# Encoder layer on eight cores: the next tile's projections placed behind the up-projection, with three key/value slots, input loads on another queue and fixed bank turns

## The chip, the cores and the metric

The program runs on the 8 cores of one Trainium2 chip, one sequence per core; the cores exchange nothing. The metric is the device time of the slowest core in microseconds. Three runs of the kernel before took 3011.19, 3140.6 and 3153.34 us, median 3140.6 us; the profiled execution took 2999.33 us.

## The reference, cut to what matters

```python
h = layer_norm(concat([meta, x]))                 # 16 meta tokens + 4096, width 1024
z = h @ w_in                                      # pool values, c_q, c_kv, k_rope, gate logits
q = rms_norm(c_q) @ w_uq;  q_rope = rope(q_rope)  # 8 heads, 64 + 32 wide
k_nope, v = rms_norm(c_kv) @ w_uk, rms_norm(c_kv) @ w_uv
o = softmax(mask(q @ k.T)) @ v                    # block-causal: all earlier tiles are visible
y_pool = (window_means(v_pool) - v_pool) @ pool_w
h = layer_norm(ALPHA*h + (g0*(y_pool @ p_pool) + g1*(o @ p_mla)) @ w_out)
a = causal_conv3(h @ w_up);  f = (silu(a[:2816]) * a[2816:]) @ w_down
out = layer_norm(ALPHA*h + f)[16:]
```

## The kernel before, in words

The sequence is cut into NT = 8 tiles of 512 tokens, behind a piece of 16 meta tokens (tile -1). Each engine runs its own program; semaphores tie them together (`S.up` signals, `S.at` is what is waited for).

**Periods.** Period i (`period`, in the program of each engine) does the feed-forward part of tile i and, woven into it, the query, key and value projections and the attention of tile i+1. Its order is written once in `stage_order` (L130) and walked by all engines. The dense tokens are 352 up-projection matmuls (22 channel groups of 2 branches of 8), then 88 down-projection matmuls of the first output half, then 88 of the second. `("front2",)` is put ahead of dense token 32, so inside the up-projection; attention tokens of tile i+1 are spread evenly over the dense tokens 356 to 519. Marks put the pooling windows of tile i+1 and the input normalisation of tile i+2 (`xstat`, `xnorm`, `xcast`) at fixed dense tokens from 360 on. Between two periods stand `merge` of tile i+1 (gates, pooled and attention branch, output projection), `front1` of tile i+2 (input projection), and the transposes of tile i+1.

**Up-projection.** Each of the 44 branch groups fills one PSUM bank on TensorE. ScalarE writes the first tap (L714), VectorE adds two taps (L988, L991), ScalarE takes SiLU (L720), VectorE multiplies (L1005). TensorE can be eight banks ahead of L991.

**`front2`.** TensorE does 16 groups: two pairs for the rotary part of the queries (`qr`, `qw`), four for the rest of them (`qp`), four for keys (`kp`), four for values. VectorE rotates (L870, L873, four adds L878, twice); its scratch `ra`, `rb` lies in the arena. ScalarE makes 20 copies (L637, L646, L651).

**Attention.** A block is a score matmul (L422, banks 2 and 3 in turn), an exponential on ScalarE (L669) and a value matmul (L440, banks 0 and 1 by head). Tile j has 8 x (1 + 4j + 4) blocks. A head ends in a reciprocal and a product on VectorE (L924, L927). Earlier keys and values come back from memory in units of up to 1024 keys into `kslots`: NK = 2 slots. A unit is loaded when the last value matmul of the unit before it in its slot is done; keys and values of a slot share one semaphore, and the first score of a unit waits for both.

**Banks.** `Banks.take` gives banks in turn within a span; `span` changes the span and leaves the turn where it is. The down-projection uses banks 4 to 7; its second half waits there for L1023, which adds the first half to the residual.

**Queues.** SyncE loads weights (6 slots) and key/value units in the order in which slots are released. ScalarE's queue loads the input: `load_x(i+2, 2)` and `(i+2, 3)` where the order has `xstat` 2 and 3 (dense tokens 434 and 468), `load_x(i+3, 0)` and `(i+3, 1)` at the end of the period. Each waits for the buffer's former rows to be stored and cast. GpSimd's queue stores keys and values, rows of the residual and the output, and does small sums (`halo_sums`, L1106, L1109).

Of the kernel before, what the change touches and what calls it, by code (L numbers as in the profile page):

```python
# [13 lines left out]
T = 512  # L14
# [7 lines left out]
NK = 2  # L22
# [52 lines left out]
class Banks:  # L75
# [9 lines left out]

    def take(self, *keys):
        i = self.i
        if i < self.lo or i >= self.hi:
            i = self.lo
        self.i = i + 1 if i + 1 < self.hi else self.lo  # L90
        return i, self.swap(i, *keys)
# [38 lines left out]
def stage_order(i, NT):  # L130
# [10 lines left out]
    first, last = 356, len(dense) - 8  # L141
    weight = [1.0 if first <= n < last else 0.0 for n in range(len(dense))]
    total = sum(weight)
    marks = {}
    if more:
        marks[2 * 16] = [("front2",)]
        for g in range(4):
            marks[360 + 28 * g] = [("window", g)]
# [41 lines left out]
def build_once(NT, table, strict):  # L190
# [17 lines left out]
    with st:  # L208
# [11 lines left out]
        halo = [sb(f"halo{i}", [128, 2 * NFC * 2], F32) for i in range(2)]  # L220
# [30 lines left out]
        ra, rb = sq[3], sq[4]  # L251
        cv = [cc[0][:, 0:528], cc[0][:, 528:1056], cc[1][:, 0:528], cc[2][:, 0:528], cc[1][:, 528:1056], cc[2][:, 528:1056]]
        ptmp = cv[4:6]
        hbn = [qa[:, s * D:(s + 1) * D] for s in range(4)]
        halo_v = [t[:].rearrange("p (b c t) -> p b c t", b=2, t=2) for t in halo]
# [30 lines left out]
        def tensor_program(pe):  # L286
# [6 lines left out]
            def unit(key):  # L293
                used[key[1]].append(key)
                pe.wait_ge(*S.at(("landed", key)))
                return slot_of(key)
# [128 lines left out]
            def value(j, k):  # L425
# [7 lines left out]
                if kind == "meta":  # L433
                    V = vmeta[0:NMETA, h * 128:(h + 1) * 128]
                elif kind == "past":
                    V = slot_of(ukey)[:, 1024 + blk * 128:1024 + (blk + 1) * 128]
                else:
                    V = vcur[:, (h * 4 + blk) * 128:(h * 4 + blk + 1) * 128]
# [48 lines left out]
            def period(i):  # L487
                down_bank, wd = {}, {}
                banks.span(0, 8)
# [68 lines left out]
            for i in range(NT):  # L558
# [8 lines left out]
                banks.span(2, 8)  # L567
# [4 lines left out]
        def scalar_program(act):  # L572
            def load_x(j, s):
# [149 lines left out]
            def period(i):  # L723
                for tok in ORDER[i]:
# [26 lines left out]
            load_x(-1, 0)  # L751
            load_rope(-1)
            load_x(0, 1)
            act.wait_ge(*S.at(("landed", "consts")))
            act.wait_ge(*S.at(("half", 0)))
            load_x(0, 0)
            for j in (-1, 0):
                front1(j)
                if j < 0:
                    load_x(0, 2)  # L760
                    load_x(0, 3)
# [4 lines left out]
                if j == 0 and NT > 1:  # L766
                    load_x(1, 0)
                    load_x(1, 1)
                attention(j)
                if j == 0 and NT > 1:  # L770
                    load_x(1, 2)
                    load_x(1, 3)
                merge(j)
            if NT > 2:
                load_x(2, 0)
                load_x(2, 1)
# [9 lines left out]
        def vector_program(dve):  # L786
# [75 lines left out]
            def front2(j):  # L862
                Tt = size(j)[0]
                for r in range(2):
# [3 lines left out]
                    elif j >= 0:  # L868
                        dve.wait_ge(*S.at(("pmin", j - 1, 3)))
# [224 lines left out]
        def gpsimd_program(pool):  # L1094
# [23 lines left out]

            def load_residual(j, s):
# [69 lines left out]
            mixer_norm(0)  # L1189
            for i in range(NT):  # L1190
# [12 lines left out]
                for s in range(4):  # L1203
                    output_norm(i, s)
                    if s > 0 and i + 1 < NT:
# [8 lines left out]
        def sync_program(sp):  # L1214
# [11 lines left out]
            def load_past(key):  # L1226
# [3 lines left out]
                if hi == j * T:  # L1230
# [3 lines left out]
                    *S.dma(f"past_in{sl}", ("landedk", key)))  # L1234
# [121 lines left out]
```

## Time and profile before

| | us |
|---|---|
| three runs | 3011.19, 3140.6, 3153.34 |
| profiled execution | 2999.33 |
| its span (slowest core, core 5) | 2997.8 |
| spans of the cores | 2952.1 to 2997.8 |
| busy: PE / DVE / ACT / POOL | 2397.5 / 1794.1 / 1484.1 / 253.7 |

On the profiled core the first up-projection matmul of period 0 starts at 481 us, and periods 1 to 7 start theirs at 761, 1057, 1381, 1713, 2074, 2453 and 2847 us. A busy PE is not a PE at its peak, since matmuls overlap and their ends are modelled. The shares are averages over stages with different limits, so each stage is read by itself. PEclk in the table of stretches is the granted clock, 1.0 being 2.4 GHz and 0.5 being 1.2 GHz.

### The profile page before, as it was taken

The numbers are of one execution on the slowest core, as the hardware profiler recorded it, in microseconds if no ns is written. First come the engines' busy times: TensorE is split into PE (matmuls) and PEld (weight loads), VectorE is DVE, ScalarE is ACT, GpSimd is POOL, SyncE is SP. The second block draws the span as 40 slices with busy tenths as digits, with TensorE's granted clock in tenths as the row PEclk, the third lists the DMA queues.
The fourth block names the chain that finished last, engine by engine and source line by source line (L and its number), as shares of the span: only waits on it lengthen the run. The fifth ranks groups of instructions, "written<-read, shape, count | busy, mean of one in ns | idle before, by whom it ended". The sixth has DMA issues, their size and how long they took to land.

```text
span 2997.8 us, 42174 instructions; the slowest of 8 cores (2952.1 to 2997.8 us)
## 1 busy us (share of the span) xinstructions
PE 2397.5 (80%) x11008; PEld 1008.7 (34%) x11008; DVE 1794.1 (60%) x2516; ACT 1484.1 (50%) x2919; POOL 253.7 (8%) x490
## 2 busy tenths in 40 slices
PE   0055549989988997898889997888988889788795
PEld 0021214434433443334333442334423344233342
DVE  2226417887786777557854786446844478321785
ACT  0024205552666266625576367744577545677151
POOL 2111101201000100010000100000000010000100
PEclk9996779999989998999899998899989999799898
DMA  9999883455434543454345553454534445233442
GB/s 158 148 227 175 138 156 110 145 164 182 156 108 143 188 154 108 125 199 138 106 132 139 187 165 94 118 154 148 169 96 118 128 166 169 64 90 88 169 141 78
DMA packets 131825, 422.71 MB, mean 141 GB/s; under 512 B 16000, under 2 KB 23424, under 8 KB 130736
## 3 DMA queue, kind: packets, MB, share of 16 engines
q1 hardware_dynamic: 103904, 303.87, 33.9%
q0 software_dynamic: 20320, 94.94, 14.9%
q10 hardware_dynamic: 7376, 21.19, 2.4%
q8 instruction: 105, 1.72, 0.2%
q14 instruction: 120, 0.98, 0.1%
HBM read 401.43 MB, written 77.92 MB: 160 GB/s over the span
## 4 chain that ended last, share of the span: by engine, by line
PE 45%; DVE 19%; DMA 15%; issue 11%; ACT 6%; another core or an unknown queue 2%; POOL 1%; DVEq 1%; SPq 0%; ACTq 0%; POOLq 0%
PE ps L312 17%; DVE sb_cc L988 7%; PE ps L523 7%; PE ps L422 7%; PE ps L440 6%; DMA sb_kslot<-kvv 5%; DMA sb_wslot<-wtb 5%; DVE sb_cc L991 4%; PE ps L480 3%; ACT sb_pt L669 3%; PE ps L507 3%; DMA sb_xr<-x 2%; DMA res<-sb_xr 2%; DVE sb_rec L924 2%
## 5 line engine op out<-in xcount | busy, mean ns | idle before, releaser
L669 ACT ACTIVATE sb_pt<-ps 128x512 bf16<-128x512 f32 (+5 forms) x1224 | 678.0, 561 | 247.4 <-PE ps L422 196.1
L507 PE MATMUL ps<-sb_hTh,sb_wslot 128*128 128x512 bf16 x2816 | 618.0, 381 | 1.6 <-DVE sb_hTh L980 1.2
L523 PE MATMUL ps<-sb_wslot,sb_arena 128*128 128x512 bf16 x1408 | 519.3, 401 | 118.9 <-DVE sb_cc L991 89.6
L312 PE MATMUL ps<-sb_hTx,sb_wslot 128*128 128x512 bf16 (+2 forms) x1872 | 416.8, 372 | 116.9 <-DMA sb_wslot<-wtb 73.4
L924 DVE RECIPROCAL sb_rec<-ps 64x512 f32<-64x512 f32 (+1 forms) x72 | 217.0, 3014 | 406.4 <-PE ps L440 404.4
L422 PE MATMUL ps<-sb_qa,sb_kslot 96*128 96x512 bf16 x896 | 361.5, 404 | 67.9 <-DMA sb_kslot<-kvv 45.3
L507 PEld LDWEIGHTS ps<-sb_hTh,sb_wslot 128*128 128x128 bf16 x2816 | 274.5, 98 | 336.3 <-issue 16.0
L440 PE MATMUL ps<-sb_pt,sb_kslot 128*128 128x512 bf16 x896 | 355.1, 396 | 0.0
L714 ACT ACTIVATE sb_cc<-ps,sb_consts 128x512 f32<-128x512 f32 x352 | 273.3, 776 | 142.0 <-DVE sb_arena L1005 102.1
L312 PEld LDWEIGHTS ps<-sb_hTx,sb_wslot 128*128 128x128 bf16 (+1 forms) x1872 | 174.0, 102 | 336.6 <-issue 163.2
L991 DVE SCALAR_TENSOR_TENSOR sb_cc<-ps,sb_consts,sb_cc 128x510 f32<-128x510 f32 x352 | 263.4, 748 | 38.4 <-DVE sb_cc L988 2.3
L988 DVE SCALAR_TENSOR_TENSOR sb_cc<-ps,sb_consts,sb_cc 128x511 f32<-128x511 f32 x352 | 262.8, 747 | 36.6 <-ACT sb_cc L714 35.7
L691 ACT ACTIVATE sb_cc<-ps,sb_consts 128x512 f32<-128x512 f32 (+1 forms) x144 | 92.4, 644 | 316.8 <-PE ps L312 302.3
L523 PEld LDWEIGHTS ps<-sb_wslot,sb_arena 128*128 128x128 bf16 x1408 | 140.1, 100 | 256.7 <-issue 176.1
L720 ACT ACTIVATE sb_cc<-sb_cc 128x512 f32<-128x512 f32 x176 | 111.1, 631 | 182.5 <-DVE sb_cc L997 182.4
L422 PEld LDWEIGHTS ps<-sb_qa,sb_kslot 96*128 96x128 bf16 x896 | 89.6, 100 | 298.8 <-issue 279.6
L312 PE MATMUL ps<-sb_cn,sb_wslot 128*128 128x512 bf16 (+1 forms) x288 | 70.9, 384 | 138.1 <-DMA sb_wslot<-wtb 70.6
L1106 POOL TENSOR_SCALAR sb_stat<-sb_stat 128x1 f32<-128x1 f32 (+1 forms) x98 | 58.7, 599 | 1386.2 <-DVE sb_stat L793 1384.2
L480 PE MATMUL ps<-sb_wslot,sb_arena 128*128 128x512 bf16 (+1 forms) x528 | 120.0, 386 | 22.4 <-DMA sb_wslot<-wtb 20.8
L1005 DVE TENSOR_TENSOR sb_arena<-sb_cc 128x512 bf16<-128x512 f32 x176 | 120.2, 683 | 11.9 <-ACT sb_cc L720 11.9
L790 DVE BATCH_NORM_STATS2 sb_stat<-sb_xr 128x6 f32<-128x512 f32 (+1 forms) x33 | 22.8, 692 | 173.0 <-DMA sb_xr<-x 172.4
L440 PEld LDWEIGHTS ps<-sb_pt,sb_kslot 128*128 128x128 bf16 x896 | 90.4, 101 | 83.8 <-issue 20.7
(103 smaller groups left out, 2323.0 us busy)
## 6 DMA issues: line engine op xcount, KB each, us to landing
sb_wslot<-wtb SPq DMA_DIRECT2D x454, 512.0 KB, 4.1
wtb<-wts POOLq DMA_DIRECT2D x54, 512.0 KB, 29.8
sb_kslot<-kvv SPq DMA_DIRECT2D x96, 256.0 KB, 4.9
sb_kslot<-kvk SPq DMA_DIRECT2D x96, 192.0 KB, 3.6
sb_xr<-x ACTq DMA_DIRECT2D x32, 512.0 KB, 6.9
res<-sb_xr POOLq DMA_DIRECT2D x32, 512.0 KB, 5.6
sb_htm<-res POOLq DMA_DIRECT2D x32, 512.0 KB, 7.3
out<-sb_htm POOLq DMA_DIRECT2D x32, 512.0 KB, 4.5
```

The costliest lines, as they stand in the source:

```text
L312: ins = pe.matmul(ps[b][0:lhsT(i).shape[1], 0:Tt], lhsT=lhsT(i), rhs=rhs(i), start=i == 0, stop=i == n - 1)
L422: pe.matmul(ps[b][0:M, n0:Tt], lhsT=K, rhs=qa[0:96, h * T + n0:h * T + Tt], start=True, stop=True).then_inc(*S.up("pe_scored", ("s", j, k)))
L440: pe.matmul(ps[o][:, n0:Tt], lhsT=V, rhs=pt[k % NP][0:M, n0:Tt], start=first, stop=last).then_inc(*S.up("pe_valued", ("pv", j, k)))
L480: ins = pe.matmul(ps[b][0:R, :], lhsT=arena[:, (8 + kc) * T + s * 128:(8 + kc) * T + s * 128 + R], rhs=wo[kc // 4][:, (kc % 4) * 512:(kc % ...
L507: ins = pe.matmul(ps[b][:, :], lhsT=wu[:, kc * 256 + br * 128:kc * 256 + (br + 1) * 128], rhs=hTh[:, kc * T:(kc + 1) * T], start=kc == 0, ...
L523: ins = pe.matmul(ps[b][:, :], lhsT=arena[:, kc * T + s * 128:kc * T + (s + 1) * 128], rhs=wd[kc // 4][:, (kc % 4) * 512:(kc % 4 + 1) * 51 ...
L669: act.activation(out=p[0:M, n0:Tt], in_=ps[2 + k % 2][0:M, n0:Tt], func=AF.Exp, scale=ATTN_SCALE).then_inc(*S.up("act_exped", sig))
L714: act.activation(out=c[:, 0:T], in_=p[:, :], func=AF.Identity, bias=cst(C_CB + ch), scale=cst(C_CW + 88 + ch)).then_inc(*S.up("act_conv", ...
L924: dve.reciprocal(out=rec[0:64, 0:Tt], in_=o[64:128, 0:Tt]).then_inc(*S.up("dve_attn", ("rec", j, h)))
L988: dve.scalar_tensor_tensor(out=c[:, 1:T], in0=p[:, 0:T - 1], scalar=cst(C_CW + 44 + ch), in1=c[:, 1:T], op0=ALU.mult, op1=ALU.add).then_in ...
L991: dve.scalar_tensor_tensor(out=c[:, 2:T], in0=p[:, 0:T - 2], scalar=cst(C_CW + ch), in1=c[:, 2:T], op0=ALU.mult, op1=ALU.add).then_inc(*S. ...
L1005: dve.tensor_tensor(out=arena[:, jc * T:(jc + 1) * T], in0=cv[d][:, 0:T], in1=cv[4 + d][:, 0:T], op=ALU.mult).then_inc(*S.up("dve_glu", (" ...
```

## The change

- `front2` goes from dense token 32 to 352, between up- and down-projection; attention starts at token 376, with threefold weight on tokens 440 to 443.
- The rotary scratch `ra`, `rb` moves to `cv[2]`, `cv[4]`, so the rotation waits for the product of group 20; the meta halo moves into `oT`, which makes room for a third slot (NK = 3).
- Keys of a slot get their own semaphore: scores wait for keys, the first value matmul for values.
- Bank turns are set at the start of each period and of each merge.
- The input loads go from ScalarE's queue to GpSimd's; `store_keys(i+1)` goes behind `halo_sums(i+1)`.

```diff
-NK = 2
+NK = 3
...
+    def start(self, lo, hi, i):
+        self.lo, self.hi, self.i = lo, hi, i
...
-    first, last = 356, len(dense) - 8
-    weight = [1.0 if first <= n < last else 0.0 for n in range(len(dense))]
+    first, last = 376, len(dense) - 8
+    weight = [(3.0 if 440 <= n < 444 else 1.0) if first <= n < last else 0.0 for n in range(len(dense))]
...
-        marks[2 * 16] = [("front2",)]
+        marks[352] = [("front2",)]
...
-        ra, rb = sq[3], sq[4]
+        ra, rb = cv[2], cv[4]
...
-                pe.wait_ge(*S.at(("landed", key)))
+                pe.wait_ge(*S.at(("landedk" if key[1] == "kv" else "landed", key)))
...
+                    if blk == 0:
+                        pe.wait_ge(*S.at(("landed", ukey)))
                     V = slot_of(ukey)[:, 1024 + blk * 128:1024 + (blk + 1) * 128]
...
-                banks.span(0, 8)
+                banks.start(0, 8, 2 if i == 0 and NT > 1 else 0)
...
-                banks.span(2, 8)
+                banks.start(2, 8, 2)
                 if i + 1 < NT:
                     merge(i + 1)
...
-                        if tok[1] >= 2:
-                            load_x(i + 2, tok[1])
-                if i + 3 < NT:
-                    load_x(i + 3, 0)
-                    load_x(i + 3, 1)
...
-                    elif j >= 0:
-                        dve.wait_ge(*S.at(("pmin", j - 1, 3)))
+                    elif j >= 1:
+                        dve.wait_ge(*S.at(("glu", j - 1, NFC - 2)))
...
+            def load_x(j, s):
+                before = (j, s - 2) if s >= 2 else (j - 1, s + 2)
+                pool.wait_ge(*S.at(("rstored",) + before))
+                pool.wait_ge(*S.at(("hb", "in") + before))
+                pool.dma_start(out=xr[s % 2][:, :], in_=x_d[j * T + s * 128:j * T + (s + 1) * 128, :]).then_inc(
+                    *S.dma(f"x_next{s % 2}", ("xin", j, s)))
...
-                        if jc == 10 and NT > 1:
-                            store_keys(1)
-                elif i + 1 < NT:
-                    store_keys(i + 1)
                 if i + 1 < NT:
                     halo_sums(i + 1, 0, NFC)
+                    store_keys(i + 1)
                 if i + 2 < NT:
                     for s in range(4):
                         input_norm(i + 2, s)
+                        if s in (1, 2):
+                            load_x(i + 2, s + 1)
+                        elif s == 3 and i + 3 < NT:
+                            load_x(i + 3, 0)
                 for s in range(4):
                     output_norm(i, s)
+                    if s == 0 and i + 3 < NT:
+                        load_x(i + 3, 1)
...
-                    *S.dma(f"past_in{sl}", ("landedk", key)))
+                    *S.dma(f"past_keys_in{sl}", ("landedk", key)))
```

## Rows read from the trace of the kernel before

**Rows 1.** The page, its head: the span and the cores.
```profile
span 2997.8 us, 42174 instructions; the slowest of 8 cores (2952.1 to 2997.8 us)
```

**Rows 2.** Stretches: their length, each engine's busy time, granted clock, DMA share, GB/s.
```profile
2074.00:2166.00 92.00, 87.54 (x394) 38.39 (x392) 77.36 (x126) 56.99 (x121) 1.80 (x2) 0.98 0.48 157
...
2560.00:2765.00 205.00, 179.01 (x700) 64.02 (x699) 47.97 (x42) 158.95 (x298) 1.03 (x3) 0.95 0.35 86
2847.00:2926.00 79.00, 78.55 (x351) 34.51 (x350) 65.91 (x109) 40.20 (x57) 0.00 (x0) 0.97 0.43 140
1151.00:1172.00 21.00, 8.92 (x19) 2.14 (x20) 18.14 (x28) 10.55 (x20) 1.36 (x4) 0.52 0.03 10
...
587.00:668.00 81.00, 71.72 (x313) 29.16 (x311) 66.35 (x67) 46.94 (x106) 9.97 (x16) 0.91 0.48 136
```

**Rows 3.** Timeline of DVE, periods 5 and 7: start, length, what, idle before.
```profile
2079.14 0.74 DVE L988 SCALAR_TENSOR_TENSOR sb_cc<-ps,sb_consts,sb_cc 128x511 f32<-128x511 f32 x1
...
2087.36 0.69 DVE L870 TENSOR_TENSOR sb_arena<-ps,sb_ropet 128x512 f32<-128x512 f32 x1
...
2088.76 2.83 DVE L878 TENSOR_TENSOR sb_qa<-sb_arena 32x512 bf16<-32x512 f32 x4
...
2099.93 0.75 DVE L988 SCALAR_TENSOR_TENSOR sb_cc<-ps,sb_consts,sb_cc 128x511 f32<-128x511 f32 x1 [4.01 <-ACT sb_cc L714]
...
2179.46 0.75 DVE L991 SCALAR_TENSOR_TENSOR sb_cc<-ps,sb_consts,sb_cc 128x510 f32<-128x510 f32 x1
...
2851.48 0.75 DVE L988 SCALAR_TENSOR_TENSOR sb_cc<-ps,sb_consts,sb_cc 128x511 f32<-128x511 f32 x1 [5.02 <-ACT sb_cc L714]
...
2939.60 0.75 DVE L991 SCALAR_TENSOR_TENSOR sb_cc<-ps,sb_consts,sb_cc 128x510 f32<-128x510 f32 x1
```

**Rows 4.** Timeline, period 5: ScalarE's first and last front2 copies, TensorE's wait between.
```profile
2085.20 4.91 ACT L637 ACTIVATE sb_qa<-ps 64x512 bf16<-64x512 f32 x8
...
2095.68 2.07 ACT L651 ACTIVATE sb_vcur<-ps 128x512 bf16<-128x512 f32 x4
...
2092.53 1.19 PE L312 MATMUL ps<-sb_cn,sb_wslot 128*128 128x512 bf16 x4 [3.14 <-DVE sb_arena L870]
```

**Rows 5.** Timeline where up- turns to down-projection, periods 6 and 7.
```profile
2559.32 1.01 PE L523 MATMUL ps<-sb_wslot,sb_arena 128*128 128x512 bf16 x2 [1.52 <-DVE sb_cc L991]
...
2562.25 1.07 ACT L669 ACTIVATE sb_pt<-ps 16x512 bf16<-16x512 f32 x2
...
2934.60 0.58 PE L523 MATMUL ps<-sb_wslot,sb_arena 128*128 128x512 bf16 x1 [8.19 <-DVE sb_cc L991]
```

**Rows 6.** Timeline of period 1 where the second down half starts.
```profile
910.92 0.34 ACTq L590 DMA_DIRECT2D sb_xr<-x  x1
...
917.41 0.69 DVE L790 BATCH_NORM_STATS2 sb_stat<-sb_xr 128x6 f32<-128x512 f32 x1 [7.13 <-DMA sb_xr<-x]
...
919.85 0.58 PE L523 MATMUL ps<-sb_wslot,sb_arena 128*128 128x512 bf16 x1 [6.60 <-DVE sb_htm L1023]
```

**Rows 7.** Waits, whole span: who waited for whom, total us, times, longest.
```profile
PE ps L422 <- DMA sb_kslot<-kvv: 45.3, 33, 3.1
...
PE ps L523 <- DVE sb_htm L1023: 28.8, 11, 6.6
...
PE ps L312 <- DVE sb_htm L1023: 25.8, 13, 3.7
```

**Rows 8.** Timeline of period 6: one values load, and the wait for it.
```profile
2599.21 0.42 SPq L1235 DMA_DIRECT2D sb_kslot<-kvv  x1
...
2604.93 0.38 PE L422 MATMUL ps<-sb_qa,sb_kslot 96*128 96x512 bf16 x1 [2.32 <-DMA sb_kslot<-kvv]
```

**Rows 9.** Page, DMA issues of GpSimd's queue: count, KB, median us to landing.
```profile
sb_htm<-res POOLq DMA_DIRECT2D x32, 512.0 KB, 7.3
```

**Rows 10.** Timeline of POOL in period 1: the same operation twice.
```profile
898.90 1.30 POOL L1106 TENSOR_SCALAR sb_stat<-sb_stat 128x1 f32<-128x1 f32 x1 [17.28 <-DVE sb_stat L793]
...
919.18 0.22 POOL L1106 TENSOR_SCALAR sb_stat<-sb_stat 128x1 f32<-128x1 f32 x1 [15.69 <-DVE sb_stat L793]
```

More of the change, by code:

```diff
@@ L219, in build_once @@
         vmeta = sb("vmeta", [128, 1024], BF16)
-        halo = [sb(f"halo{i}", [128, 2 * NFC * 2], F32) for i in range(2)]
+        halo1 = sb("halo1", [128, 2 * NFC * 2], F32)
         hadd = sb("hadd", [128, 2 * NFC * 2], F32)
@@ L250, in build_once @@
         sq = [arena[:, (10 + 2 * i) * T:(12 + 2 * i) * T].bitcast(F32) for i in range(5)]
-        ra, rb = sq[3], sq[4]
         cv = [cc[0][:, 0:528], cc[0][:, 528:1056], cc[1][:, 0:528], cc[2][:, 0:528], cc[1][:, 528:1056], cc[2][:, 528:1056]]
         ptmp = cv[4:6]
+        ra, rb = cv[2], cv[4]
         hbn = [qa[:, s * D:(s + 1) * D] for s in range(4)]
-        halo_v = [t[:].rearrange("p (b c t) -> p b c t", b=2, t=2) for t in halo]
+        halo_v = [t.rearrange("p (b c t) -> p b c t", b=2, t=2) for t in (oT[:, 0:8 * NFC].bitcast(F32), halo1[:])]
         hadd_v = hadd[:].rearrange("p (b c t) -> p b c t", b=2, t=2)
@@ L572, in scalar_program, with load_first_x @@
         def scalar_program(act):
-            def load_x(j, s):
+            def load_first_x(j, s):
                 if j < 0:
@@ L750, in scalar_program @@
             act.dma_start(out=consts[:], in_=consts_d).then_inc(*S.dma("consts_in", ("landed", "consts")))
-            load_x(-1, 0)
+            load_first_x(-1, 0)
             load_rope(-1)
-            load_x(0, 1)
+            load_first_x(0, 1)
             act.wait_ge(*S.at(("landed", "consts")))
             act.wait_ge(*S.at(("half", 0)))
-            load_x(0, 0)
+            load_first_x(0, 0)
             for j in (-1, 0):
@@ L759, in scalar_program @@
                 if j < 0:
-                    load_x(0, 2)
-                    load_x(0, 3)
+                    load_first_x(0, 2)
+                    load_first_x(0, 3)
                 latent_norm(j)
@@ L766, in scalar_program @@
                 if j == 0 and NT > 1:
-                    load_x(1, 0)
-                    load_x(1, 1)
+                    load_first_x(1, 0)
+                    load_first_x(1, 1)
                 attention(j)
                 if j == 0 and NT > 1:
-                    load_x(1, 2)
-                    load_x(1, 3)
+                    load_first_x(1, 2)
+                    load_first_x(1, 3)
                 merge(j)
-            if NT > 2:
-                load_x(2, 0)
-                load_x(2, 1)
             for i in range(NT):
@@ L867, in front2 @@
                         dve.wait_ge(*S.at(("qs", j, 3)))
-                    elif j >= 0:
-                        dve.wait_ge(*S.at(("pmin", j - 1, 3)))
+                    elif j >= 1:
+                        dve.wait_ge(*S.at(("glu", j - 1, NFC - 2)))
+                    elif j == 0:
+                        dve.wait_ge(*S.at(("mg", -1, 7)))
                     dve.tensor_tensor(out=ra[:, 0:Tt], in0=ps[BK[("qr", j, r)]][:, 0:Tt], in1=ropet[:, 0:Tt], op=ALU.mult).then_inc(
@@ L1189, in gpsimd_program @@
             mixer_norm(0)
+            if NT > 2:
+                load_x(2, 0)
+                load_x(2, 1)
             for i in range(NT):
```

## The prediction

> **What bounds the kernel now.** I read the page's head, then stretches, timelines of single engines where stages meet, and last the waits. The profiled execution took 2999.3 us for a span of 2997.8 us [rows 1]; the median of the runs shown is 3140.6 us, 4.7% above it. The sum is made against 2999.3 us and scaled at the end.
>
> The up-projection of period 5 (its first line) [rows 2] is VectorE's: from the first tap (2079.14) to the end of the last (2180.21) it is 101.1 us; in the last period, which has no front2, 2851.48 to 2940.35 is 88.9 us, 4.04 us a channel group [rows 3]. TensorE could do a group in 3.6 us (351 matmuls in 79 us, so 0.22 us each [rows 2]) and stands eight banks ahead, then waits. Where the up-projection ends its clock falls: 21 us at 0.52 in period 2 [rows 2], matmuls at 1.2 GHz, 0.44 us apart instead of 0.22. Attention starts only when the last convolution has emptied its banks: the exponentials start 3 us behind it in period 6 [rows 5]. From there an early period is TensorE's, with VectorE close behind (66.35 of 81 us in period 0), a late one is shared by TensorE and ScalarE: 158.95 of 205 us in period 6 for 264 blocks, so 0.60 us each [rows 2]. In both, TensorE stops: 45.3 us for key/value units, 28.8 us where the second down half waits for banks [rows 7].
>
> **The move of front2** (seven periods, i = 0 to 6). On VectorE it takes the time from its first rotation to the next tap, 2087.36 to 2099.93: 12.6 us. Its own work is less, two pairs of 0.7 us and two times 2.83 us, 8.4 us; the difference of the two periods is 12.2 us [rows 3]. I take 12.2, since VectorE has no other gap there; the last convolution then ends at c, 12.2 us earlier. TensorE's query groups run in the waits for banks ahead of c and cost nothing; if that cover went, 24 matmuls would cost 5.3 us. Behind c stands a chain: the first rotation at c + 0.3; the third key group waits for a bank that the third rotation multiply empties, 5.2 us after the first (2092.53 against 2087.36) [rows 3, 4]; then 4 key, 8 value and 24 down matmuls, 36 by 0.22 = 8 us, or 16 us at the lower clock. Attention starts at c + 13.5 to c + 21.5. I take c + 16: the clock is low when the chain begins, but the matmuls run without a pause from there. ScalarE's 20 copies end 12.6 us after their start (2085.20 to 2097.75) [rows 4], about c + 11, ahead of that; SiLU and product of the last group follow, and are needed only 84 down matmuls later. The last group's SiLU now waits behind the copies on ScalarE, the layer-norm and pooling work behind it on VectorE, some 10 us after c: no later than before.
> Before, attention started 1 us behind the old end with 4 down matmuls done, and lost 4 us more to the low clock, 8 us at half rate. Now it starts 3.8 us behind the old end with 24 done, 20 by 0.22 = 4.4 us ahead. Where TensorE paces: 3.8 - 5 - 4.4 = -5.6, less 1 us for denser attention, -4.5 us. Where ScalarE paces, the first exponential comes at c + 17.7, 5.5 us behind the old end instead of 3: +2.5 us. In period 0 VectorE, with 8.4 us more, is full: 0. Three periods by -4.5, three by +2.5: **-6 us**. Bounds: 12.6 saved and the short chain, -9.5 us in three periods and nothing in the late ones, -29; 8.4 saved and the long chain, +3.7 us in four periods (-8.4 + 21.5 - 5 - 4.4) and +11.8 in three (-8.4 + 21.5 + 1.7 - 3), +50.
>
> **The input loads.** In period 1 ScalarE issues the load at 910.92, VectorE waits for it 7.13 us until 917.41, L1023 stands behind that on VectorE, and TensorE 6.60 us behind L1023 [rows 6]. Now GpSimd issues the load behind the normalisation at dense token 408, 26 tokens ahead of the statistics at 434; these with their attention tokens are over 10 us even in period 0 (49 matmuls). The nearest load of that queue lands in 7.3 us [rows 9]. What is late next at this place is a reciprocal ahead of L1023; the threefold weight puts attention there. Of the 28.8 us I leave 8. The matmul after such a stop took 0.58 us against 0.38 us elsewhere [rows 6, 8], so it ran at 1.2 GHz; some 3 us for each of four large stops. **-33 us**, between -5 (the waits change their cause) and -40. GpSimd is past `store_keys` by c + 12, before its first statistic; no load waits there. ScalarE loses its waits for stores: 0, they were short.
>
> **The third slot and the keys' own signal.** A values load takes 5.7 us (2599.21 to 2604.93), and TensorE stops 2.32 us for it [rows 8]. Of two slots one is freed two blocks into the other's unit; six blocks by 0.60 are 3.6 us, two too few. With three slots it is 14 blocks, 8.4 us. The link has room: DMA share 0.35 in that stretch, 0.48 under the up-projection [rows 2]. ScalarE stands idle in these stops too, so they are whole time. 42 of 45.3 us [rows 7] and 8 us for the clock behind 33 stops: **-50 us**, between -20 (slots freed later, loads slower side by side) and -60.
>
> **Bank turns.** A merge's first two pooling matmuls no longer wait for L1023 [rows 7], but the fourth to sixth groups do: 0.5 us by 7, **-3 us** (0 to -12). In the last period the down-projection's first bank is waited for 8.19 us [rows 5]; with the turn from 0 the down banks are those of groups four earlier, 4 by 2.0 us: **-8 us** (0 to -8). Weight units are the same and prefetched: 0; they are covered by the waits at c, and would cost a landing, about 4 us, without it.
>
> Sum: -6 - 33 - 50 - 3 - 8 = **-100 us**, 2899 us on the profiled execution, 3.3%. On the median this is 105 us: **3035 us**.
>
> **A rule against the change.** The third load of x now depends on GpSimd, whose L1106 took 1.30 us in one place and 0.22 in another [rows 10]. The Trainium skill, "SBUF — State Buffer", Who interferes with whom, says that GpSimd and VectorE share a port pair which one holds for a whole instruction, and that a DMA issued from GpSimd can so be starved of descriptors; its advice is the other queues. By that rule the load could lose one VectorE instruction. As a mechanism of this kernel: 1.1 us of delay by rows 10 is inside the 3 us of slack above; only if several fall together does the wait of rows 6 stay.
>
> **Rivals.**
> - *The waits move.* Reciprocals and late statistics keep TensorE stopping, ScalarE paces the late periods: third slot -20, loads -12, last period -8, 40 us in all, 3098 us. For it: the head's end stands ahead of L1023 on one queue. Against: both engines idle in the stops.
> - *GpSimd's queue is late*, and the input wait stays: -67 us, 3070 us. For: rows 10. Against: rows 9.
> - *Slower: the up-projection does not give the 12.2 us back.* If without front2 TensorE or the weights pace it, c stays, the whole chain is added: 7 by 12.2 = 85, less 6; with 5 us more in the three late periods for the long chain, the third slot at -20 and the loads at 0 this is +74, 3218 us. It decides at 94 us from first to last tap. Against: 88.9 us in the last period.
> - *All bounds on the good side:* -29 - 40 - 60 - 12 - 8 = -149 us, 2985 us.
>
> **How the numbers follow.** Forecast (-70 to -130) 0.57; waits move 0.22; GpSimd late 0.08; slower 0.05; more 0.08. About 2%, 63 us on the median, is what a measurement of this kernel tells from no change. Faster by more: 0.56 of the forecast, 0.08, and 0.08 of the two small-gain cases: 0.72; slower 0.05; within 0.23. The runs of one kernel lie between 3011 and 3153 us, so a median may fall near the lower end as well: the forecast less its scatter from there is 2875 us; the upper end, with the waits moved, is 3100 us.
>
> **What would show it.** First to last tap near 89 us in every period; attention 16 us behind it with 24 down matmuls done; no wait of L422 for kslot; L790 not waiting for x; L523 behind L1023 under 10 us; the last down-projection 8 us earlier. The prediction falls if first to last tap stays over 94 us, or if period 6 still takes about 205 us from the last tap.

## The result, and the profile after

The changed kernel took 2898.53 us in the median of four runs (2878.37 to 2961.87); the kernel before, with one more run, 3077.96 us. The ratio is 0.9564, 95% interval 0.9506 to 0.9623, so 4.4% faster; a second set of runs gave 0.9585 (0.9564 to 0.9606), 124 us of 2992. In some runs of either kernel the cores of one die ran at a lower clock and took longer; ratios and mean spans leave them out, the two medians above hold them. Below, gains are a ratio's distance from 1, or from 0.9585 for an undoing, times 2992 us.

The time is that of the slowest core. In the second set the mean span of the eight cores fell by 105 us (2962.7 to 2858.0) and the slowest core's by 121: the cores also lie closer together, 22 us from the shortest to the longest where it was 47.

The page's head of the changed kernel, and its DMA issues for the input:

```profile
span 2876.8 us, 42301 instructions; the slowest of 8 cores (2854.2 to 2876.8 us)
...
sb_xr<-x POOLq DMA_DIRECT2D x24, 512.0 KB, 6.7
```

The span fell from 2997.8 us [rows 1] by 121 us. Stretches of the changed kernel (length, then busy time of PE, PEld, DVE, ACT, POOL; granted clock; DMA share; GB/s): the up-projection of period 5, period 6 behind its last tap, the last up-projection from its first tap on.

```profile
2001.00:2094.00 93.00, 84.79 (x375) 35.47 (x374) 82.26 (x136) 53.91 (x119) 0.00 (x0) 0.97 0.40 128
2455.00:2651.00 196.00, 183.73 (x725) 64.76 (x725) 56.25 (x56) 169.62 (x315) 2.85 (x6) 0.97 0.37 101
2737.00:2812.00 75.00, 74.34 (x342) 32.85 (x339) 66.34 (x111) 39.55 (x57) 0.00 (x0) 1.00 0.46 148
```

Period 2 from just behind the last up-projection matmul into attention, in the kernel before and in the changed one:

```profile
1151.00:1185.00 34.00, 20.71 (x71) 6.84 (x72) 23.89 (x34) 20.01 (x40) 3.87 (x7) 0.70 0.23 73
```

```profile
1111.00:1146.00 35.00, 23.29 (x78) 7.80 (x79) 29.56 (x45) 22.44 (x42) 3.97 (x7) 0.81 0.42 136
```

The granted clock is 0.81 over this boundary where it was 0.70. The 21 us at 0.52 [rows 2] are the first part of it, and start 12.6 us ahead of the end of the last tap. Period 6 behind its last tap is 196 us instead of 206. VectorE's timeline of period 5 (start, length, what; idle before in brackets), from the first tap over the last one to the rotations:

```profile
2005.70 0.75 DVE L987 SCALAR_TENSOR_TENSOR sb_cc<-ps,sb_consts,sb_cc 128x511 f32<-128x511 f32 x1
...
2093.05 0.75 DVE L990 SCALAR_TENSOR_TENSOR sb_cc<-ps,sb_consts,sb_cc 128x510 f32<-128x510 f32 x1
...
2094.14 0.69 DVE L869 TENSOR_TENSOR sb_cc<-ps,sb_ropet 128x512 f32<-128x512 f32 x1
...
2098.47 0.69 DVE L869 TENSOR_TENSOR sb_cc<-ps,sb_ropet 128x512 f32<-128x512 f32 x1
```

First to last tap is 88.1 us, against 101.1 [rows 3]; the rotations stand behind. TensorE behind the same tap: the last key groups, values, 25 down matmuls in a row, the first score.

```profile
2099.31 1.87 PE L315 MATMUL ps<-sb_cn,sb_wslot 128*128 128x512 bf16 x4 [2.22 <-DVE sb_cc L869]
2100.97 2.38 PE L392 MATMUL ps<-sb_wslot,sb_cn 128*128 128x512 bf16 x8
2103.18 5.56 PE L528 MATMUL ps<-sb_wslot,sb_arena 128*128 128x512 bf16 x25
2108.67 0.38 PE L425 MATMUL ps<-sb_qa,sb_kmeta 96*16 96x512 bf16 x1
```

Attention starts at 2108.67, 14.9 us behind the tap's end at 2093.80. Period 1 where the second down half starts, GpSimd and then VectorE:

```profile
880.30 0.53 POOL L1123 DMA_DIRECT2D sb_xr<-x  x1
```

```profile
888.64 0.69 DVE L787 BATCH_NORM_STATS2 sb_stat<-sb_xr 128x6 f32<-128x512 f32 x1 [0.85 <-DMA sb_xr<-x]
...
890.27 3.36 DVE L923 RECIPROCAL sb_rec<-ps 64x512 f32<-64x512 f32 x1
...
894.34 2.46 DVE L1022 SCALAR_TENSOR_TENSOR sb_htm<-sb_htm,ps 128x512 f32<-128x512 f32 x4
```

The wait for x is 0.85 us instead of 7.13 [rows 6]; a reciprocal now stands ahead of L1022 (L1023 before). The last period, first tap, and where TensorE turns to the down-projection:

```profile
2736.48 0.75 DVE L987 SCALAR_TENSOR_TENSOR sb_cc<-ps,sb_consts,sb_cc 128x511 f32<-128x511 f32 x1 [5.02 <-ACT sb_cc L719]
```

```profile
2811.66 0.38 PE L528 MATMUL ps<-sb_wslot,sb_arena 128*128 128x512 bf16 x1 [0.21 <-issue]
2813.56 0.38 PE L528 MATMUL ps<-sb_wslot,sb_arena 128*128 128x512 bf16 x1 [1.52 <-DVE sb_cc L990]
```

The one stop of 8.19 us [rows 5] is now 0.21 us, with three of 1.5 us behind it. TensorE's waits (engine, line, releaser: total us, times, longest):

```profile
PE ps L315 <- DVE sb_cc L990: 46.8, 45, 1.3
...
PE ps L315 <- DVE sb_htm L1022: 22.5, 10, 3.2
...
PE ps L315 <- DVE sb_cc L869: 16.8, 8, 3.1
...
PE ps L528 <- DVE sb_htm L1022: 13.4, 6, 5.7
...
PE ps L528 <- DVE sb_cc L990: 4.6, 3, 1.5
```

The largest wait that the move takes away, in the kernel before, is the one of the down-projection for the last taps:

```profile
PE ps L523 <- DVE sb_cc L991: 89.6, 28, 9.5
```

It is 4.6 us now; the query, key and value matmuls (L315) stand in its place, and wait 46.8 us for the taps (L990) and 16.8 us for the rotations (L869). No row for kslot is left, of 45.3 us [rows 7] (34.8 to 47.1 us over the eight cores). L528 behind L1022 is 13.4 us instead of 28.8 (over the cores 11.9 to 14.4 instead of 28.8 to 34.0), L315 behind it 22.5 instead of 25.8. Period by period, from its first up-projection matmul to its last down matmul:

| period | 0 | 1 | 2 | 3 | 4 | 5 | 6 | 7 |
|---|---|---|---|---|---|---|---|---|
| before | 186.6 | 203.8 | 228.7 | 241.6 | 270.4 | 287.7 | 312.1 | 133.4 |
| after | 180.7 | 194.4 | 210.7 | 230.9 | 248.6 | 271.2 | 288.5 | 126.1 |
| less | 6 | 9 | 18 | 11 | 22 | 17 | 24 | 7 |

These are 114 us; the merges give 2, the prologue 7 (it ends between 463 and 475 us in the kernels below, so this is scatter), the tail takes 1. The balance of TensorE over these stages, the whole stretch of before and of after as one row each:

```profile
481.00:2980.00 2499.00, 2204.96 (x9985) 923.70 (x9980) 1615.59 (x2233) 1387.45 (x2695) 189.83 (x375) 0.94 0.45 137
```

```profile
475.00:2858.00 2383.00, 2193.03 (x9967) 909.01 (x9965) 1613.45 (x2233) 1384.49 (x2694) 197.59 (x397) 0.96 0.46 144
```

TensorE idles 294 us before and 190 after: 104 of the 116 us are idle time removed, 12 are busy time, for the same matmuls.

### The profile page after: what moved, and what is told of

The parts are those of the page before. It is cut to its first block, busy times and chain, and to the rows that moved or that the text cites. A ratio compares the mean times of both kernels' runs of the same rounds, so it can differ in the third digit from the quotient of the medians.

```text
span 2876.8 us, 42301 instructions; the slowest of 8 cores (2854.2 to 2876.8 us)
## 1 busy us (share of the span) xinstructions
PE 2388.3 (83%) x11008; PEld 995.1 (35%) x11008; DVE 1791.4 (62%) x2516; ACT 1481.7 (52%) x2919; POOL 262.5 (9%) x514
## 3 DMA queue, kind: packets, MB, share of 16 engines
q1 hardware_dynamic: 103904, 303.87, 35.2%
q0 software_dynamic: 23776, 107.52, 16.8%
## 4 chain that ended last, share of the span: by engine, by line
PE 51%; DVE 18%; issue 12%; DMA 8%; ACT 7%; another core or an unknown queue 2%; POOL 1%; DVEq 1%; ACTq 0%; POOLq 0%; SPq 0%
PE ps L315 18%; PE ps L528 8%; PE ps L425 8%; DVE sb_cc L987 8%; PE ps L445 7%; ACT sb_pt L674 5%; DMA sb_wslot<-wtb 5%; DVE sb_cc L990 4%; PE ps L512 4%; PE ps L485 3%; DMA res<-sb_xr 2%; DVE sb_rec L923 2%; PE ps L327 1%; DMA wtb<-wts 1%
## 5 line engine op out<-in xcount | busy, mean ns | idle before, releaser
L512 PE MATMUL ps<-sb_hTh,sb_wslot 128*128 128x512 bf16 x2816 | 624.4, 380 | 8.7 <-DVE sb_cc L990 7.6
L315 PE MATMUL ps<-sb_hTx,sb_wslot 128*128 128x512 bf16 (+2 forms) x1872 | 419.8, 374 | 117.7 <-DMA sb_wslot<-wtb 72.4
L528 PE MATMUL ps<-sb_wslot,sb_arena 128*128 128x512 bf16 x1408 | 474.0, 385 | 18.3 <-DVE sb_htm L1022 13.4
L425 PE MATMUL ps<-sb_qa,sb_kslot 96*128 96x512 bf16 x896 | 344.9, 385 | 27.3 <-ACT sb_pt L674 22.7
L445 PE MATMUL ps<-sb_pt,sb_kslot 128*128 128x512 bf16 x896 | 345.1, 385 | 0.0
L315 PEld LDWEIGHTS ps<-sb_hTx,sb_wslot 128*128 128x128 bf16 (+1 forms) x1872 | 174.7, 103 | 339.7 <-issue 167.9
L990 DVE SCALAR_TENSOR_TENSOR sb_cc<-ps,sb_consts,sb_cc 128x510 f32<-128x510 f32 x352 | 263.4, 748 | 38.0 <-DVE sb_cc L987 1.8
L315 PE MATMUL ps<-sb_cn,sb_wslot 128*128 128x512 bf16 (+1 forms) x288 | 93.7, 460 | 168.7 <-DMA sb_wslot<-wtb 70.4
L528 PEld LDWEIGHTS ps<-sb_wslot,sb_arena 128*128 128x128 bf16 x1408 | 137.4, 98 | 132.0 <-issue 43.9
L485 PE MATMUL ps<-sb_wslot,sb_arena 128*128 128x512 bf16 (+1 forms) x528 | 121.0, 389 | 16.8 <-DMA sb_wslot<-wtb 15.2
L935 DVE SCALAR_TENSOR_TENSOR sb_cc<-sb_cc,ps 128x512 f32<-128x512 f32 (+1 forms) x72 | 45.1, 627 | 99.1 <-PE ps L315 96.5
```

The source lines that it names most:

```text
L315: ins = pe.matmul(ps[b][0:lhsT(i).shape[1], 0:Tt], lhsT=lhsT(i), rhs=rhs(i), start=i == 0, stop=i == n - 1)
L425: pe.matmul(ps[b][0:M, n0:Tt], lhsT=K, rhs=qa[0:96, h * T + n0:h * T + Tt], start=True, stop=True).then_inc(*S.up("pe_scored", ("s", j, k)))
L445: pe.matmul(ps[o][:, n0:Tt], lhsT=V, rhs=pt[k % NP][0:M, n0:Tt], start=first, stop=last).then_inc(*S.up("pe_valued", ("pv", j, k)))
L485: ins = pe.matmul(ps[b][0:R, :], lhsT=arena[:, (8 + kc) * T + s * 128:(8 + kc) * T + s * 128 + R], rhs=wo[kc // 4][:, (kc % 4) * 512:(kc % ...
L512: ins = pe.matmul(ps[b][:, :], lhsT=wu[:, kc * 256 + br * 128:kc * 256 + (br + 1) * 128], rhs=hTh[:, kc * T:(kc + 1) * T], start=kc == 0, ...
L528: ins = pe.matmul(ps[b][:, :], lhsT=arena[:, kc * T + s * 128:kc * T + (s + 1) * 128], rhs=wd[kc // 4][:, (kc % 4) * 512:(kc % 4 + 1) * 51 ...
```

## The experiments

`A` below is the changed kernel. Theory: the gain is the plain sum of separate stops of TensorE removed. Rival: the parts fill or uncover each other's stops, so that a part's worth depends on what stands beside it.

**Undoing one part.** front2 back inside, the rest as changed:

```diff
-marks[352] = [("front2",)]          first = 376   ra, rb = cv[2], cv[4]
+marks[2 * 16] = [("front2",)]       first = 356   ra, rb = sq[3], sq[4]
```

> front2 back at dense token 32, attention from token 356, rotary scratch back in the arena; third slot, split signals, bank turns, load queue and the threefold weight stay. Theory A (the forecast's terms): the move is worth 6 us, so about 2886 us, ratio 0.958; first to last tap back at 101 us, exponentials again 3 us behind it. Theory B (the surplus of some 20 us over the forecast lies in the move): 2905 to 2910 us, ratio 0.965. If the move is a loss, the time falls under that of the changed kernel.

0.9588 (0.956 to 0.9615): the move is worth 1 us, give or take 10. First to last tap is 101 us again, and the stage behind the last tap is shorter by as much: 184.6 us in period 6 (after: 195.8), 144.6 in period 4 (155.5). With the set turns the first score need not wait for the last tap. TensorE, then VectorE, period 5:

```profile
2096.38 0.58 PE L425 MATMUL ps<-sb_qa,sb_kmeta 96*16 96x512 bf16 x1 [4.86 <-DVE sb_cc L988]
2098.49 0.59 PE L425 MATMUL ps<-sb_qa,sb_kslot 96*128 96x512 bf16 x1 [1.53 <-DVE sb_cc L988]
```

```profile
2097.60 0.75 DVE L988 SCALAR_TENSOR_TENSOR sb_cc<-ps,sb_consts,sb_cc 128x510 f32<-128x510 f32 x1
```

Attention starts 2.0 us ahead of the tap's end (2098.35). The other undoings:

```diff
undo_slot:    -NK = 3
              +NK = 2
undo_keys:    -("landedk" if key[1] == "kv" else "landed", key)
              +("landed", key)
undo_banks:   -banks.start(0, 8, 2 if i == 0 and NT > 1 else 0)   banks.start(2, 8, 2)
              +banks.span(0, 8)                                   banks.span(2, 8)
undo_weight:  -3.0 if 440 <= n < 444 else 1.0
              +1.0
undo_loads:   the calls of load_x back in the program of ScalarE, as before
```

> Two key/value slots instead of three, all else as changed. Theory A: 50 us back, about 2930 us, ratio 0.973, with 40 to 50 us of waits of L425 for kslot, none in the two first periods. Theory C (with the keys' own signal two slots are nearly enough, since keys land 1 us before values and the first value matmul comes two blocks later): 20 us or less back, under 2900 us, waits under 20 us.

0.9686 (0.9638 to 0.9733), 30 us. With two slots but the keys' own signal, TensorE's wait is for keys, and smaller than the 45.3 us of before, here on core 2 (7.5 to 17.8 us over the cores):

```profile
PE ps L425 <- DMA sb_kslot<-kvk: 16.0, 12, 2.5
```

> Keys and values of a slot share one semaphore again and a score waits for both, with three slots, all else as changed. Theory A: three slots cover both, 0 to 2 us, ratio 0.958 to 0.960. Theory F (units still arrive late and the split hides it): 10 us or more, with waits of L425 for kslot.

0.9594 (0.9569 to 0.962), 3 us, not to be told from none: with three slots no score waits for a unit either way. So the 30 us above are not all that the slot is worth: the signal stays there and does part of its work.

> The input loads back on ScalarE's queue at their old places, all else as changed. Theory A: 33 us back, about 2913 us, ratio 0.967; L789 waits 7 us and more for x at the third row block in every period from 1 on, and TensorE at L528 behind L1022 about 29 us in all instead of 13. Theory D (the threefold weight and the later attention already cover the wait): 10 us or less.

0.9663 (0.9642 to 0.9685), 23 us, and the wait of before is there (30.3 to 40.4 us over the cores):

```profile
PE ps L528 <- DVE sb_htm L1030: 37.1, 7, 9.0
```

> Bank turns run on as before (the span is changed, the turn is not set), all else as changed. Theory A (the forecast's terms, last period 8 us and merges 3 us): 11 us slower than the changed kernel, ratio 0.962. Theory E (the turn also decides how long the projections behind the up-projection wait for their banks): 20 to 40 us slower, attention more than 16 us behind the last tap in every second period.

0.9648 (0.9621 to 0.9675), 19 us: in the traces 5 in the last period (130.9 us against 126.1) and 5 in the merges (637.7 against 632.3 in all).

> Attention spread with equal weight over dense tokens 376 to 519, all else as changed. Theory A (the threefold weight hides what is left of the wait where the second down half starts): 5 to 10 us slower, ratio 0.961, L528 behind L1022 20 us in all or more instead of 13. Rival: it moves the wait by a few blocks only, 0 to 2 us.

This set gives no ratio. Its profiled execution took 2867.72 us against the 2870 of the changed kernel; behind the last tap its periods agree with those of the changed kernel within 3.1 us, six of seven of them a little shorter. The wait that the threefold weight was to shorten is shorter without it:

```profile
PE ps L528 <- DVE sb_htm L1022: 10.1, 4, 7.0
```

Over the cores it is 8.9 to 10.1 us, against 11.9 to 14.4 with the weight; 20 us or more were expected. The threefold weight shows no gain, and the run doesn't exclude a small one.

> The changed kernel again, as the yardstick for the three kernels that follow on the same chip. Both theories: 0.956 of the kernel before, about 2880 us; first to last tap 88 to 89 us in every period, attention 15 to 16 us behind the last tap.

0.9585 (0.9564 to 0.9606), as said.

The undoings add up to 76 us, not 124. So the parts were also put alone on the kernel before.

**One part alone.** The edits are those of the change, each by itself; slot_only takes the halo's place in `oT` with it, and front_only the new scratch and the later key stores of GpSimd, which undo_front left as changed.

> The kernel before with three key/value slots (and the meta halo in oT, for the room), nothing else. Theory A (forecast): 50 us faster, ratio 0.983. Undoing the slot cost 30 us; theory G (the parts overlap in what the low clock costs, so each alone is worth more than its undoing) says 50 to 55 us. If the parts need each other, under 30 us.

> The kernel before with front2 behind the up-projection, attention from token 376 (with equal weight), the scratch moved and the keys stored later, nothing else. Theory A (forecast): 6 us faster. Undoing it in the changed kernel cost 0; theory H says that here, with the old turns, it is worth 20 to 30 us, since it and the set turns fill the same wait of 89.6 us at the boundary.

> The kernel before with the input loads on GpSimd's queue at the new places, nothing else. Theory A (forecast): 33 us faster, ratio 0.989; undoing it cost 23 us. L790 waits for x no more behind the first period, L523 behind L1023 10 us or less in all. Rule of the shared port: the loads land late and the ratio stays at 1.

> The kernel before with the bank turns set at the start of each period and merge, nothing else. Theory A (forecast): 11 us. Theory H (with front2 inside the up-projection the set turn lets attention start before the last tap, as it did with only front2 put back: 2 us ahead of it instead of 1 behind, and TensorE runs on between): 30 to 40 us, ratio 0.988.

| alone on the kernel before | ratio (95%) | gain, us | mean span less by, us | forecast |
|---|---|---|---|---|
| third slot | 0.9798 (0.9767 to 0.9828) | 60 | 48 | 50 |
| move of front2 | 0.9867 (0.9819 to 0.9914) | 40 | 36 | 6 |
| input loads | 0.9938 (0.9909 to 0.9968) | 19 | 20 | 33 |
| bank turns | 0.9966 (0.9924 to 1.0007) | 10 | 13 | 11 |

The interval of the last holds 1. With the loads alone TensorE's wait behind L1023 falls to 10.1 us and the one for key/value units is 50.9 on the profiled core; with the third slot alone the second is gone and the first is 37.4 (33.9 to 40.1 over the cores, median 35.2, where it was 32.4: the slot adds 3 us to it, not the 9 that the two profiled cores show). The sum is 129 us, near the whole. The move is worth 40 us alone and 1 us undone.

**Pairs.** undo_front_banks takes both the move and the set turns out of `A`; front_slot and front_loads put two parts on the kernel before.

> The changed kernel with front2 back at dense token 32 and with the set bank turns taken back (third slot, keys' signal and the loads on GpSimd kept). With the set turns the move was worth nothing (0.9588 against 0.9585); alone on the kernel before it was worth 40 us. Theory A, move and set turns fill the same wait at the start of attention: attention starts 1 us behind the last tap again, the last period has 40 us behind its last tap, and the kernel is 35 to 50 us slower than the changed one: ratio 0.971 to 0.976. Theory B, the move's 40 us came from somewhere else (its overlap is with the third slot or the loads): then taking both back costs only the turns' own 19 us, ratio 0.964 to 0.966.

0.964 (0.9584 to 0.9696): 17 us for both, what the turns alone cost. The move's 40 us were not taken over by the turns.

> The kernel before with two parts: front2 at dense token 352 and the third slot (halo buffer in oT for its room). Alone they were worth 40 and 60 us; the move undone in the changed kernel was worth nothing. Theory A, both remove the same stops for key/value units (the later start gives the loads time): together they are worth 60 to 75 us, ratio 0.975 to 0.980. Theory B, the move's gain is taken over by the input loads instead: together the two are worth their sum, 95 to 105 us, ratio 0.965 to 0.968.

0.9652 (0.9607 to 0.9697), 104 us, the plain sum: the move adds 44 us to the third slot.

> The kernel before with two parts: front2 at dense token 352 and the input loads on GpSimd's queue. Alone they were worth 40 and 19 us. Theory A, the move overlaps with the third slot and not with the loads: together 59 us or more, ratio 0.975 to 0.980. Theory B, the move and the loads take away the same wait of TensorE behind L1023: together 40 to 45 us, ratio 0.985 to 0.987.

0.9828 (0.9754 to 0.9902), 51 us, near the sum of 59 and too wide to tell more. The mean spans are less scattered: 36 us for the move, 20 for the loads, 41 for both, so they overlap by some 15 us, with two slots, equal weight and the old turns. The wait behind L1023 overlaps by as much: in the median of the cores it is 32.4 us before, 18.3 with the move, 10.1 with the loads and 9.6 with both.

Another four kernels differ in the move and in the loads, all with three slots and the old turns. They are no clean square: those with the loads have the keys' signal, the threefold weight and the later key stores too, and of those without the loads only the one with the move has the later key stores. For each, one row of its stages from the first up-projection to the last down-projection, its wait at the second down half, and VectorE's wait for x. Third slot alone:

```profile
469.00:2914.00 2445.00, 2189.05 (x9978) 918.20 (x9974) 1615.45 (x2233) 1383.85 (x2695) 190.09 (x375) 0.94 0.45 140
```

```profile
PE ps L523 <- DVE sb_htm L1023: 37.4, 11, 7.8
```

```profile
DVE sb_stat L790 <- DMA sb_xr<-x: 166.5, 16, 31.6
```

Slot and move (front_slot):

```profile
468.00:2868.00 2400.00, 2197.12 (x9966) 908.36 (x9965) 1614.94 (x2232) 1379.74 (x2694) 185.80 (x375) 0.96 0.46 143
```

```profile
PE ps L523 <- DVE sb_htm L1025: 19.0, 7, 6.6
```

```profile
DVE sb_stat L790 <- DMA sb_xr<-x: 93.4, 15, 33.2
```

Slot and loads (undo_front_banks):

```profile
466.00:2867.00 2401.00, 2179.54 (x9985) 916.04 (x9983) 1616.23 (x2233) 1385.20 (x2695) 193.94 (x397) 0.95 0.46 143
```

```profile
PE ps L528 <- DVE sb_htm L1020: 3.3, 2, 2.9
```

```profile
DVE sb_stat L787 <- DMA sb_xr<-x: 73.1, 7, 31.8
```

Slot, loads and move (undo_banks):

```profile
467.00:2864.00 2397.00, 2193.62 (x9985) 907.41 (x9983) 1613.67 (x2233) 1380.21 (x2695) 204.20 (x397) 0.96 0.46 143
```

```profile
PE ps L528 <- DVE sb_htm L1022: 13.3, 6, 5.7
```

```profile
DVE sb_stat L787 <- DMA sb_xr<-x: 72.3, 5, 30.7
```

Length less PE busy is TensorE's idle time: 256, 203, 221 and 203 us. Without the new loads the move takes 53 us of idle away and adds 8 us of busy time, 45 us net. With them it takes away 18 and adds 14, 4 us net. The wait behind L1023 tells most of the difference of 35: the move brings it from 37.4 to 19.0 without the loads, and from 3.3 to 13.3 with them, 28 us apart (25 in the medians of the cores). VectorE's wait for x says why: the move alone brings it from 166.5 to 93.4 us, most of the way to the 73.1 of the loads, and with the loads in place it changes nothing there. So the move and the loads in part cure the same stop, where the second down half waits for VectorE and VectorE for x.

How much of the move's 40 us that explains is not shown. With two slots the overlap is some 15 us and the move still adds 21 us of mean span to the loads; that it adds nothing in the changed kernel may also come from the weight, the signal or the key stores, none of which was crossed with the move. The wait behind L1023 itself is 19.0 us with move and slot but without the new loads, and 37.1 in undo_loads, which has the threefold weight, the signal and the set turns besides.

The added busy time is mainly the query, key and value matmuls, 80 us of busy time before the move and 98 to 102 behind it: they stood in pauses of the up-projection and now run behind it, where four took 1.87 us (0.47 us each, so 1.2 GHz) in the row of period 5 above.

**Versions that go further.** split_kv puts the four key and four value groups one by one into the up-projection (tokens 80, 96 to 192), where ScalarE copies them and VectorE has nothing to do; only the queries stay behind it, the plain ones first.

```diff
+for n in range(8):
+    marks[80 + 16 * n] = [("kv2", n)]      # one key or value group each
 marks[352] = [("front2",)]                 # now queries only
```

> A new version: key and value groups of the next tile, which need ScalarE and no VectorE, go one by one into the up-projection ahead of dense tokens 80, 96, ... 192; only the query part stays behind it, its plain groups first, the rotary ones last. If the chain behind the last tap is what keeps the move of front2 from paying, attention starts about 9 us behind the last tap instead of 15, the last tap stays at 88 us: 6 us in each of seven periods, about 2830 us, ratio 0.945. Rival (ScalarE's copies hold up the first tap inside the up-projection): first to last tap grows by 5 us and more and eats it, ratio 0.955 to 0.960.

0.9491 (0.9469 to 0.9513), 2839.85 us median: 28 us under the changed kernel. Period 5 behind the last tap:

```profile
2064.33 7.13 PE L559 MATMUL ps<-sb_wslot,sb_arena 128*128 128x512 bf16 x25
2072.62 0.38 PE L456 MATMUL ps<-sb_qa,sb_kmeta 96*16 96x512 bf16 x1 [1.17 <-DVE sb_qa L918]
```

The score waits for the last rotation; attention starts 9.7 us behind the tap (after: 14.9), and first to last tap is still 88.1 us.

```diff
split_364:    -first, last = 376, len(dense) - 8
              +first, last = 364, len(dense) - 8
```

> split_kv with attention's first token at dense token 364 instead of 376, so 12 down-projection matmuls fewer ahead of it and more beside it. Theory A, the chain of queries ends before the 12 matmuls: attention starts 2 us earlier (near 7.5 us behind the last tap) and late periods shorten by 2 us each: ratio 0.944 to 0.948. Theory B, the start is set by the query groups' banks: the start stays at 9 to 10 us, the ratio at 0.948 to 0.951.

0.9497 (0.9451 to 0.9542): the start stays at 9.7 us. The rotation sets it, not the 25 down matmuls; with 12 fewer of them TensorE waits for it, 29.7 us over seven periods.

pool_product and pool_more are split_kv with the products of 6 and of 10 of the 22 channel groups on GpSimd:

```diff
+if jc % 3 == 1 and jc < 19:      # pool_more: jc % 2 == 1 and jc < 21
+    pool.tensor_tensor(out=arena[...], in0=cv[d], in1=cv[4 + d], op=ALU.mult)
+else:
     dve.tensor_tensor(...)
```

> split_kv with the product of six channel groups of the up-projection (groups 1, 4, 7 ... 16) moved from VectorE to GpSimd. Theory A, VectorE alone sets 4.04 us a channel group: each moved product frees one 512-column instruction, first to last tap falls from 88 us to 82 to 85 us in every period, and the kernel takes 20 to 40 us less than split_kv: ratio 0.936 to 0.943. Theory B, GpSimd and VectorE hold each other up, or TensorE paces the groups next: first to last tap stays at 87 to 92 us, ratio 0.947 to 0.960.

> pool_product with ten channel groups' products on GpSimd (every odd group below 21) instead of six. Theory A, VectorE still sets the pace: first to last tap falls by another 1.5 to 2.5 us from 85.2 us, and the ratio is 0.930 to 0.936. Theory B, TensorE's 79 us of matmuls and GpSimd's own halo sums set it now: first to last tap stays at 85 us or rises, ratio 0.938 to 0.948.

0.939 (0.9362 to 0.9419), 2812.64 us, with first to last tap at 85.2 us; and 0.9348 (0.9278 to 0.9417), with 83.5 us. That is 0.5 us a product moved, so VectorE still paces the up-projection down to there. GpSimd in pool_product, and VectorE beside it:

```profile
1971.72 1.27 POOL L1199 TENSOR_TENSOR sb_arena<-sb_cc 128x512 bf16<-128x512 f32 x1 [36.00 <-ACT sb_cc L768]
```

```profile
1971.53 0.75 DVE L1035 SCALAR_TENSOR_TENSOR sb_cc<-ps,sb_consts,sb_cc 128x510 f32<-128x510 f32 x1
1972.29 0.75 DVE L1032 SCALAR_TENSOR_TENSOR sb_cc<-ps,sb_consts,sb_cc 128x511 f32<-128x511 f32 x1
```

Both versions beat both kernels. Between them 0.0042 is inside the wider interval of the two.

## Why the prediction was right or wrong

The direction held, and 2898.5 us lies in the range; the forecast of 3035 us missed, and with it the size: 105 us off 3140.6 is 3.3%, while the runs gave 4.2 to 4.4%. Each part removed the wait that it was meant for, or most of it; what the parts are worth, alone and together, came out otherwise than in the sum.

- **The scaling, the step that failed first.** "The median of the runs shown is 3140.6 us", and "on the median this is 105 us: **3035 us**". A fourth run brought that median to 3077.96, and five later sets of runs of the kernel before have medians of 2992 to 2998 us. The profiled execution (2999.3) was the typical run, the median the odd one. The sum on it gave 2899 us; its counterpart after took 2878.4 us. The sum missed by 21 us, the scaling added 136. That the sum came so near is in part luck: its terms missed both ways, as below. And the sum went by the slowest core, where some 16 us of the gain are the cores' lying closer together; against the mean span, which fell by 105 us, its 100 is nearly exact.
- **The terms of the third slot and the loads.** Together they were too small: forecast 33 + 50 = 83 us; the two with the keys' signal, the weight and the later key stores gave 108 us (91 to 125; undo_front_banks). In the slot's term the price of the clock was too small: on the profiled cores of before and of the slot alone, idle time fell by 38 us (42 forecast) and busy time by 16 (8 forecast). The loads alone gave 19 us (10 to 27), less than the 33 forecast, although the wait behind L1023 fell by 19 us on the profiled cores (28.8 to 10.1). I took that wait as it stood, 28.8 us [rows 7], the lowest of the eight cores (median 32.4). Both terms depend on company: slot 60 alone and 30 undone, where the keys' signal does part of its work; loads 19 alone and 23 undone, but 48 on top of the slot (108 - 60, with the three others).
- **The move of front2.** Forecast -6 us. In the changed kernel it is worth 1 us, within 10: the working (12.2 us saved, the chain paid behind the last tap) held, with 12.9 us saved in the up-projection and 13.1 us given back behind the tap in the mean of periods 0 to 6 of undo_front. But alone it is worth 40 us (26 to 54). The step that missed here is that the move was priced at its own place only: it also lets VectorE wait less for x (166.5 to 93.4 us with the slot) and the second down half less for VectorE (37.4 to 19.0), and this the loads would have cured. That accounts for some 15 of the 40 us; where the rest goes in the changed kernel stays open.
- **The bank turns.** Forecast 3 + 8 = 11; undone 19 us (9 to 29 by the two intervals), alone 10. The last period gave 7 of its 8 us; whether the merges gave more than the 3 forecast is inside the intervals.
- **The keys' signal and the weight.** The signal stood in the slot's term and adds nothing to it, although it is what keeps two slots at some 14 us of waits (11.5 to 22.2 over the cores, keys and values together). The weight stood in the loads' term and did the opposite of what it was put there for: 8.9 to 10.1 us of the wait without it, 11.9 to 14.4 with it.
- **The clock.** I counted 20 us for stops that leave the next matmuls at 1.2 GHz. Busy time of TensorE fell by 12 us: the right kind, less of it, since the chain behind c takes some back. The query, key and value matmuls take 97 us of busy time where they took 79.

The markers: first to last tap 89 (measured 87.7 to 88.9), no wait for kslot, 24 down matmuls ahead of attention (25), and 0.85 us for x held. Attention at c + 16 came at c + 14.9 to 16.5. L523 behind L1023 was to be under 10 us and is 13.4. The last down-projection is 7.4 us earlier behind its tap, for 8.

The rivals: "the up-projection does not give the 12.2 us back" is out by the first number; "the waits move" is out, except for the 13.4 us. "GpSimd's queue is late" is out too: the loads land in 6.7 us in the median and VectorE waits 0.85 us where it had waited 7.13. The port rule of the Trainium skill ("SBUF — State Buffer", Who interferes with whom), by which a descriptor write of GpSimd can be starved, would have left the wait of rows 6; the trace shows no such delay here.

What stays open: slot and loads together are 29 us above the sum of the two alone, with an uncertainty of some 21 us; by the mean spans it is 25 (93 against 48 and 20). The slot lengthens L1023's stop by 3 us only, so it uncovers little of it. The kernel with both also has the keys' signal, the threefold weight and the later key stores, and which of them brings the surplus was not tried. Undoing the loads in the changed kernel costs 23 us, as much as the wait grows by (24); on top of the slot alone they bring 48 us for a wait shorter by 34. Of the other 14 us, 10 are busy time, 2189 us against 2180 in the rows above.

## What to carry to other kernels

Take the execution that the profile was made of as the base; a median of three runs that lies 5% above it can be the odd number. Read a wait on all cores before pricing it: it was 28.8 us on the profiled one and 32.4 in the median. Where two edits end at the same waiting instruction (here the first matmul of the second down half), price them together: with one cure in place the other is worth less. Test a part both alone and undone; either number by itself would have misjudged the move of front2 (40 or 1 us), and what it gains, a short up-projection, is kept at a lower price where the keys and values stay inside it. And when two parts are crossed, keep everything else fixed: three small edits that came along here leave it open how much of that difference is the stop that both cure.

## What the runs showed of the hardware

- A product of 128x512 took 1.27 us on GpSimd (48 of them, mean 1273 ns) and 0.68 us on VectorE. Beside it, VectorE's instructions kept their 0.75 us, with the mean of L1035 at 749 ns (748 for L990 in the changed kernel, without such products). The Trainium skill, "SBUF — State Buffer", Who interferes with whom, says that a VectorE instruction with two SBUF inputs contends with a GpSimd one that reads SBUF; the instructions beside the product here read one of their two tiles from PSUM, and the trace shows none of them longer.
- Behind the last up-projection matmul of period 2 the granted clock was 0.70 over 34 us before, of which 21 us at 0.52 [rows 2]; with the projections placed there it was 0.81 over 35 us.
